# Storing a mixture-of-experts tile in conditional pieces, and alternating its first and further tiles

## What was changed

Three parts. A tile's store becomes four conditional stores of 32 rows, each made only when the tile's count of tokens exceeds its first row; the counts come from TensorE and ScalarE reads one into a register per tile. `out_rows` is filled with zeros beforehand by 18 DMAs of 2.9 MB that ScalarE issues during attention, eight in the score steps and ten in the stick-breaking steps. And the order of tiles is changed: 32 first ones, then a further one and a first one in turn, then three further ones; for this VectorE makes two list rounds per tile in the first 28 tiles.

```diff
-MORE_TILE = ALL_ROUNDS - FIRST_ROUNDS + 1
+MORE_TILE = (ALL_ROUNDS - FIRST_ROUNDS) // 2
+MORE_FROM = MORE_TILE + 4
+ORDER = [("first", e) for e in range(MORE_FROM)]
+for _i in range(N_MORE):
+    ORDER.append(("more", _i))
+    if MORE_FROM + _i < N_EXPERTS:
+        ORDER.append(("first", MORE_FROM + _i))
+PIECE = 32
+N_FILLS = 18
...
-            for n in range(4, N_EXPERTS + 1):
-                sp.wait_ge(up_full, n - 3)
-                load_gate_up(n, n - 1)
-                sp.wait_ge(down_full, 2 * (n - 3))
-                load_down(n, n - 1)
-
-            sp.wait_ge(more_expert_ready, 2)
-            for o in range(N_MORE):
-                n = N_EXPERTS + 1 + o
+            for i, (kind, o) in enumerate(ORDER):
+                n = i + 1
+                if n < 4:
+                    continue
+                if kind == "first":
+                    sp.wait_ge(up_full, n - 3)
+                    load_gate_up(n, o)
+                    sp.wait_ge(down_full, 2 * (n - 3))
+                    load_down(n, o)
+                    continue
+                if o == 0:
+                    sp.wait_ge(more_expert_ready, 2)
...
-            for e in range(N_EXPERTS):
-                gather(e, x_index[:, :, e:e + 1])
-            pool.wait_ge(more_ready, 1)
-            for o in range(N_MORE):
-                gather(N_EXPERTS + o, more_index[:, :, o:o + 1])
+            for n, (kind, o) in enumerate(ORDER):
+                if kind == "more" and o == 0:
+                    pool.wait_ge(more_ready, 1)
+                gather(n, (x_index if kind == "first" else more_index)[:, :, o:o + 1])
...
+            zeros = log_ms[:, 0:512]
+            fill_rows = (N_EXPERTS + N_MORE) * SLOTS * 2 // (P * N_FILLS)
+            out_halves = out_rows.rearrange("r (h c) -> (r h) c", h=2).rearrange("(f p r) c -> f p r c", f=N_FILLS, p=P)
+            n_fill = 0
+
+            def fill():
+
+                nonlocal n_fill
+                if n_fill == 0:
+                    act.wait_ge(zeros_ready, 1)
+                act.dma_start(out_halves[n_fill], zeros.unsqueeze(1).broadcast_to([P, fill_rows, 512])).then_inc(filled, 16)
+                n_fill += 1
...
                     qk.wait_full(act, step)
+                    if h % 4 == 3:
+                        fill()
...
                     rows, w, u = stick_rows(key), stick_width(key), stick_no[key]
+                    if n_fill < N_FILLS:
+                        fill()
...
                     i = key[0]
+                    if i == 0:
+                        act.wait_ge(filled, 16 * N_FILLS)
...
                     if c == 0 and n >= 2:
-                        act.wait_ge(out_rows_in[n % 2], 16 * (n // 2))
+                        act.wait_ge(out_rows_in[n % 2], 16 * SLOTS // PIECE * (n // 2))
...
                 act.wait_ge(out_taken, 2 * n + 2)
-                act.dma_start(out_rows[SLOTS * n:SLOTS * n + SLOTS, :], out_stage[:, n % 2, :]).then_inc(out_rows_in[n % 2], 16)
+                kind, o = ORDER[n]
+                o += N_EXPERTS if kind == "more" else 0
+                if n == 0:
+                    act.wait_ge(count_ready, 1)
+                if o == N_EXPERTS:
+                    act.wait_ge(count_ready, 2)
+                count = act.value_load(tile_count[0:1, o:o + 1], min_val=0, max_val=NT)
+                for i in range(SLOTS // PIECE):
+                    c0 = PIECE * i
+                    act.dma_start(out_rows[SLOTS * o + c0:SLOTS * o + c0 + PIECE, :], out_stage[c0:c0 + PIECE, n % 2, :],
+                                  cond=count > c0).then_inc(out_rows_in[n % 2], 16)
...
-                if FIRST_ROUNDS + n < ALL_ROUNDS:
-                    next_of_lists(FIRST_ROUNDS + n)
+                if n < MORE_TILE:
+                    next_of_lists(FIRST_ROUNDS + 2 * n)
+                    next_of_lists(FIRST_ROUNDS + 2 * n + 1)
                 if n == MORE_TILE:
                     more_indices()
```

More of the change, by code:

```diff
@@ L342, in build @@
         more_expert = la("more_expert", [1, 2, N_MORE], I32)
+        tile_count = la("tile_count", [1, N_EXPERTS + N_MORE], I32)
+        over_count = la("over_count", [N_EXPERTS, 4])
         y_slot = la("y_slot", [P, 5, TOP_K])
@@ L411, in build @@
         more_spread, more_ready, more_expert_ready = sem("more_spread"), sem("more_ready"), sem("more_expert_ready")
+        count_ready, zeros_ready, filled = sem("count_ready"), sem("zeros_ready"), sem("filled")
         y_index_ready, y_gate_ready = sem("y_index_ready"), sem("y_gate_ready")
@@ L897, in _ @@
             pool.wait_ge(x_index_ready, 1)
-            for e in range(N_EXPERTS):
-                gather(e, x_index[:, :, e:e + 1])
-            pool.wait_ge(more_ready, 1)
-            for o in range(N_MORE):
-                gather(N_EXPERTS + o, more_index[:, :, o:o + 1])
+            for n, (kind, o) in enumerate(ORDER):
+                if kind == "more" and o == 0:
+                    pool.wait_ge(more_ready, 1)
+                gather(n, (x_index if kind == "first" else more_index)[:, :, o:o + 1])
             pool.wait_ge(y_index_ready, 1)
             for i in range(2):
-                pool.wait_ge(out_rows_in[i], 16 * len(range(i, N_TILES, 2)))
+                pool.wait_ge(out_rows_in[i], 16 * SLOTS // PIECE * len(range(i, N_TILES, 2)))
             for i, (t, j) in enumerate(YS):
@@ L1608, in _ @@
                 n = tokens(t)[1]
-                ins = mm(bank[3][0:N_EXPERTS, 0:1], chosen[0:n, t, :], ones[0:n, 0:1], start=(t == 0), stop=(t == 4))
+                mm(bank[3][0:N_EXPERTS, 0:1], chosen[0:n, t, :], ones[0:n, 0:1], start=(t == 0), stop=(t == 4))
+            for t in range(5):
+                n = tokens(t)[1]
+                ins = mm(bank[3][0:1, 320:320 + N_EXPERTS], ones[0:n, 0:1], chosen[0:n, t, :], start=(t == 0), stop=(t == 4))
             ins.then_inc(more_full, 1)
@@ L1659, in more_tokens @@
                 ins.then_inc(more_spread, 1)
+                for q in range(4):
+                    mm(bank[3][0:1, 448:448 + N_MORE], over_count[:, q:q + 1], more_sel[:, q, :], start=(q == 0), stop=(q == 3))
                 for q in range(4):
@@ L1777, in _ @@
                         dve.wait_ge(rstd_ready, 1)
+                        v.memset(log_ms[:, 0:512], 0.0).then_inc(zeros_ready, 1)
                     else:
@@ L2053, in count_over @@
                 dve.wait_ge(more_full, 1)
+                v.tensor_copy(tile_count[:, 0:N_EXPERTS], bank[3][0:1, 320:320 + N_EXPERTS]).then_inc(count_ready, 1)
+                for q in range(4):
+                    v.tensor_scalar(over_count[:, q:q + 1], bank[3][0:N_EXPERTS, 0:1], -SLOTS * (q + 1.0), None, ALU.add)
                 for q in range(4):
@@ L2134, in more_indices @@
                 v.tensor_scalar(more_expert[:, 1, :], found, 0.0, None, ALU.is_lt).then_inc(more_expert_ready, 1)
+                v.tensor_copy(tile_count[:, N_EXPERTS:], bank[3][0:1, 448:448 + N_MORE]).then_inc(count_ready, 1)
             turn_slots(0)
```

## The computation

```python
s = jax.nn.sigmoid((t @ w_router[l]).astype(jnp.float32))
_, sel = lax.top_k(s + b_router[l], TOP_K)                 # 8 of 64 experts
g = jnp.take_along_axis(s, sel, axis=-1)
g = g / jnp.sum(g, axis=-1, keepdims=True) * ROUTED_SCALE
out = (jax.nn.silu(t @ w_s_gate[l]) * (t @ w_s_up[l])) @ w_s_down[l]
...
    a = jnp.einsum('nd,edf->nef', t, w_e_gate[l, es])      # d 1024, f 128
    u = jnp.einsum('nd,edf->nef', t, w_e_up[l, es])
    hid = jax.nn.silu(a) * u * gates[:, es, None]
    out = out + jnp.einsum('nef,efd->nd', hid, w_e_down[l, es])
```

## Baseline

| | |
|---|---|
| time, median of 3 runs | 1337.69 us (1331.93 to 1343.24) |
| the profiled execution: its time | 1341.63 us |
| its span | 1339.9 us |
| TensorE busy | 1132.2 us (84%) |
| VectorE, ScalarE, GpSimd busy | 654.1, 442.5, 611.2 us |
| moved by DMA | 275.08 MB, mean 205 GB/s |
| chain that ended last | TensorE 74%, VectorE 9%, issue 6%, ScalarE 4%, DMA 4% |

### Its profile

The page is one execution under the profiler, slowest core; times in us unless marked ns, Lnnn a source line. Parts: engine busy times, 40 slices in busy tenths (PEclk is TensorE's granted clock), DMA queues, the critical chain, the costliest instruction groups (busy, mean ns, idle before and its releaser), DMA issues.

```text
span 1339.9 us, 20803 instructions
## 1 busy us (share of the span) xinstructions
PE 1132.2 (84%) x7378; PEld 893.5 (67%) x7378; DVE 654.1 (49%) x1445; ACT 442.5 (33%) x970; POOL 611.2 (46%) x673
## 2 busy tenths in 40 slices
PE   5799998999899788888799989989889999999300
PEld 2498896776755555888577767777677778888200
DVE  2607890234155568346647844444443222222398
ACT  0723432333345467337512222222222222222110
POOL 4143433322410443000177766667666677775462
PEclk9799999999899889998989999999999999999755
DMA  7732327645300000331279999999999995322693
GB/s 260 233 88 69 90 81 243 198 139 161 102 2 1 17 1 1 128 134 54 69 264 387 401 402 369 370 371 402 400 396 394 399 388 199 111 96 95 227 367 103
DMA packets 133062, 275.08 MB, mean 205 GB/s; under 512 B 25916, under 2 KB 66040, under 8 KB 132704
## 3 DMA queue, kind: packets, MB, share of 16 engines
q1 hardware_dynamic: 90736, 169.66, 35.8%
q0 software_dynamic: 27968, 52.18, 11.6%
q10 hardware_dynamic: 14256, 51.91, 9.7%
HBM read 280.50 MB, written 63.85 MB: 257 GB/s over the span
## 4 chain that ended last, share of the span: by engine, by line
PE 74%; DVE 9%; issue 6%; ACT 4%; DMA 4%; POOL 2%; DVEq 0%; POOLq 0%; SPq 0%; ACTq 0%
PE bank L1677 26%; PE bank L1688 12%; PE bank L1236 6%; PE bank L1238 6%; PE bank L1237 6%; DVE acc L2175 4%; PE bank L1362 3%; PE bank L1438 2%; DMA w_stage<-in_w_ada 1%; PE bank L1262 1%; PE bank L1482 1%; ACT hf L958 1%; DMA x_slots<-h_rows,x_index 1%; PE bank L1462 1%; PE bank L1418 1%
## 5 line engine op out<-in xcount | busy, mean ns | idle before, releaser
L1677 PEld LDWEIGHTS bank<-x_t,w_gu 128*128 128x128 f32 x3168 | 375.4, 196 | 99.9 <-issue 97.7
L1677 PE MATMUL bank<-x_t,w_gu 128*128 128x128 f32 x3168 | 382.2, 280 | 42.9 <-issue 29.7
L890 POOL DMA_INDIRECT x_slots<-h_rows,x_index x256 | 255.9, 1000 | 177.7 <-issue 76.3
L1205 ACT COPY out_stage<-bank 128x512 f32<-128x512 f32 x198 | 115.9, 585 | 264.0 <-PE bank L1688 263.9
L1236 PE MATMUL bank<-h_hi,w_hi 128*128 128x288 f32 x608 | 184.7, 304 | 4.8 <-DVE h_lo L1746 2.0
L1688 PE MATMUL bank<-w_d,hid 128*128 128x512 f32 x396 | 186.2, 593 | 0.0
L1237 PE MATMUL bank<-h_lo,w_hi 128*128 128x288 f32 x608 | 180.7, 297 | 0.0
L1238 PE MATMUL bank<-h_hi,w_lo 128*128 128x288 f32 x608 | 180.6, 297 | 0.0
L2049 DVE TENSOR_TENSOR hid<-sg,bank 128x128 f32<-128x128 f32 x99 | 28.5, 288 | 300.3 <-PE bank L1677 296.6
L890 POOL DMA_INDIRECT x_slots<-h_rows,more_index x140 | 139.6, 997 | 51.7 <-issue 43.1
L2041 DVE STREAM_TRANSPOSE x_t<-x_slots 128x1024 f32<-128x1024 f32 x99 | 122.7, 1239 | 32.7 <-DMA x_slots<-h_rows,x_index 31.9
(11 more groups left out here) (315 smaller groups left out, 1418.7 us busy)
## 6 DMA issues: line engine op xcount, KB each, us to landing
w_gu<-in_w_e_gate SPq DMA_DIRECT2D x99, 512.0 KB
w_gu<-in_w_e_up SPq DMA_DIRECT2D x99, 512.0 KB
w_d<-in_w_e_down SPq DMA_DIRECT2D x99, 512.0 KB
out_rows<-out_stage ACTq DMA_DIRECT2D x99, 512.0 KB
w_stage<-in_w_ada SPq DMA_DIRECT2D x48, 512.0 KB, 6.0
w_stage<-in_w_in SPq DMA_DIRECT2D x29, 512.0 KB, 4.1
w_stage<-in_w_out SPq DMA_DIRECT2D x8, 512.0 KB, 4.3
x_slots<-h_rows,x_index POOLq DMA_INDIRECT x256
```

The costliest lines, as they stand in the source:

```text
L890: nc.gpsimd.indirect_dma_start(x_slots[:, n % 3, QUARTER * g:QUARTER * g + QUARTER], None, quarters, bass.IndirectOffsetOnAxis(ap=index[:, ...
L1205: nc.scalar.copy(out_stage[:, n % 2, 512 * c:512 * c + 512], bank[4 + 2 * (n % 2) + c][:, :])\
L1677: ins = mm(to, w_gu[:, s, m, k, :], x[:, :, k, :], start=(k == 0), stop=(k == KD - 1))
```

## A guess before measuring

Transfers were taken to bound the first 64 tiles, TensorE's pace the later ones. 36 us gained in the tiles, less 10 us lost (VectorE 5, fills 5), gave 1338 - 36 + 10 = 1312 us, range 1290 to 1336.

## Timing with the edit

Run time went up by 1.7%.

The changed kernel takes 1361.16 us (median of 10 runs, 1352.92 to 1366.79) against 1337.78 us of the kernel before in the same runs: a ratio of 1.0174, 95% interval 1.0144 to 1.0204. It is slower by 23 us, where a gain of 26 us was forecast. The two profiled executions took 1368.59 and 1341.63 us.

A forecast was written before the change was run, and what follows sets the result against it.

The forecast's parts named there:

- The step that failed: Zero fills during attention: 52 MB written while the channel is mostly idle, issued by ScalarE, some meeting weight loads; 5 us lost.
- The way to the other side: Fills of about 7.5 us hold ScalarE for a third of 135 us; kernel ends at 1347 us; slower by over 1%: 0.10.
- the full 36 us of the tiles: Tile stage: smaller stores and alternating order make about 534 us against some 570, 36 us less.
- the 5 us for VectorE: Second list round makes VectorE's tile 4.7 us, under the pace except in five tiles with gate work; 5 us lost.
- The eight fills in the score steps: Score stage: eight fills meet the weight loads there; counted within the 5 us taken for all fills.
- The forecast's 241 matmuls: Second-stage matmuls from 680 to 1040 us, four a tile, read as 60 tiles at about 6.0 us each.
- "Nothing is lost": Tile stage: ScalarE's register load and three more issues, 0.33 us a tile, cost nothing; it waits over 2 us for matmuls.

## Looking back

### Why the prediction was wrong: a held ScalarE

**The main cause.** The kernel became slower because ScalarE was held at the issue of the zero fills. It issued one fill of 2.9 MB at each of the first ten of the 30 stick-breaking steps. Before the change such a step took 2.5 us in the mean; the channel needs 7 to 8 us for a fill (it wrote 371 GB/s). The queue took two fills at once, and each further one only as an earlier one drained, so issues took 4.8 to 9.5 us, and each next exponential waited behind one. The 30 steps grew from 75.1 to 115.5 us. With nothing but the fills added to the old kernel they lasted 115.1 us and the kernel took 42.6 us more (1382.07 against 1339.51 us). With the same fills one step in three, they lasted 75.1 us and the kernel 1320.38 us; with all fills issued by the otherwise waiting SyncE, 73.9 us and 1327.16 us. The lower granted clock of TensorE in these steps (0.70 and 0.74) did not set their length: the issues of the third to the tenth fill end 7.6 us apart in the mean (384.1 to 437.3 us), the pace at which the fills drain.

**The step that failed.** The prediction set 52 MB of writes against a channel that is mostly idle during attention, added that ScalarE issues them, and took 5 us for both. Bytes against idle time was the wrong comparison. With room for two, the tenth fill is let in only when the eighth has drained: 63.9 us after the first was issued (373.4 to 437.3 us). The first ten exponentials had stood within 22.2 us before. The right term is the difference, some 41 us; by the prediction's own 7.5 us a fill it would have been 8 x 7.5 - 22 = 38 us. It measured 40.4 us in the steps. The tiles started 49.5 us late, and of the remaining 9 us 8.3 stood at the first exponential already. That part is scatter from one execution to the next as far as can be seen: three further kernels are the same program up to that point, and they reached it at 363.7, 369.6 and 370.4 us where the changed kernel took 374.0 us and the kernel before 365.7 us.

**The way to the other side was named, its cost about right, its chance too small.** The prediction's rival was this mechanism, ScalarE held by the queue for "a third of the 135 us" of all 18 fills, that is 45 us, where 40 to 43 us were measured. Its time, 1347 us, came out low because the full 36 us of the tiles were still taken off and the 5 us for VectorE were left out. The two rates that decide it, a step of about 2.5 us against 7.5 us for a fill, could both be had from the trace of before; how many fills the queue takes in could not. It had the mechanism as an exception; by these rates it was the rule. A chance of 0.10 for slower by over 1% was too little.

**The eight fills in the score steps.** They were expected to meet the weight loads. They stand in pairs, 25 to 32 us apart, and a pair is what the queue takes: in the changed kernel none of the eight issues took over 0.66 us. With all fills kept but the ten spread out, no issue at all passed 0.66 us.

**The tiles: 36 us less forecast, and 5 us of it lost again to VectorE; 21.4 us less measured (569.4 to 548.0 us).** The forecast put the first 32 tiles at 5.65 us, the next 22 at 5.4 and the last 45 at 5.2 us.

- The smaller stores were sized rightly. Stores fell from 51.9 to 23.1 MB (forecast about 22 MB for the first tiles). With pieces in the old order a loaded tile took 5.63 us instead of 6.01 (forecast 5.65). That kernel, with the fills where they cost nothing, took 1321.29 us, 17 us less than the 1338.73 us of the kernel before. (The forecast's 241 matmuls from 680 to 1040 us are 240 in its rows, some of them counted twice at borders, but its 6.0 us a tile holds.)
- The alternating order did what was forecast behind the 32nd tile. The next 22 tiles took 119.4 us, 5.43 us each, and the following 44 took 231.0 us, 5.25 us each.
- The second list round was sized too small. It was to leave VectorE under the pace except in five tiles with gate work, 5 us in all, which makes 186 us for the first 32 tiles. They took 197.2 us; the same 32 tiles with the same pieces and one list round took 183.1 us. By single tiles it is 7.6 us more in four tiles with gate work, where VectorE was busy 26.5 of 28 us, 3.4 at the tile where the further ones are addressed, 3.6 in the first, and nothing in the rest together. The kernel with one round was profiled in its fastest execution, so part of the 14 us may be scatter.
- So order and second round together gave nothing that the runs can show: alone they took 1338.53 against 1339.51 us (ratio 0.9999, 0.9966 to 1.0033), and on top of the pieces 1320.38 against 1321.29 us. By the traces the order gained 9 to 10 us behind the 32nd tile and the second round lost 13 to 19 us in front of it; with whole stores it was 13 gained and 7 lost. A new order without the second round was not run.

**What else was held to cost nothing.** ScalarE's four conditional issues and the register load did delay its activation: in the tiles of the changed kernel VectorE waited 76.3 us in 20 waits for it, a wait that stands neither in the kernel before nor in that with the new order and whole stores. The waits of that stretch in the kernel after (us in total, times, longest):

```profile
DVE hid L2097 <- PE bank L1724: 201.0, 60, 5.3
...
DVE hid L2097 <- ACT sg L1257: 76.3, 20, 4.7
...
PE bank L1724 <- DVE hid L2097: 9.8, 7, 1.7
```

VectorE had time for it: before the change it waited 296.6 us for TensorE at the same place. TensorE, which sets the pace in most tiles, waited 9.8 us for VectorE's product. With the new order and whole stores it waited 9.3 us, with pieces and one list round 0.7 us, so this wait came with the new order and its second round and not with the conditional issues. "Nothing is lost" held for the kernel's time as far as these waits show.

The Trainium skill, in "DMA: Bandwidth & Descriptors" under "Issuing engines are not separate DMA queues", says that transfers started by ScalarE, SyncE or GpSimd run on the same 16 DMA engines, and that starting them from several engines saves only the sequencer's time, usually small beside the transfer. The first half agrees with the runs: the 16 DMA engines were full with either issuer, at 380 GB/s with SyncE and 371 with ScalarE. "Usually small" does not hold here: the sequencer's time was as long as the transfer (4.8 to 9.5 us each, where a fill drains in 7 to 8), and moving it to an engine that waited anyway took the kernel from 1361 to 1327 us.

### What to carry to other kernels

Before putting large transfers into an engine's instruction stream, compare the rate at which that stream reaches them with the rate at which one drains, not the total with the idle channel. If a step is shorter than a transfer, spread the issues or give them to an engine that has nothing to do; here one line, every third step instead of every step, was worth 41 us. And when one part of a change needs another to pay for it, as the new order needed a second list round, price both: here the one gave back what the other gained, and the smaller stores were worth as much in the old order as in the new.

### What the runs showed of the hardware

- The issue of a DMA of 2.9 MB takes 0.5 to 1.1 us while fewer than two such are under way, but the third in close succession takes 3.8 to 8.1 us and later ones 3.0 to 9.5 us. From there on, the issuing engine runs at the pace of the drain, 7.4 us a fill in the median when SyncE issued all 18 in one row.
- The engine that is held finishes what it was given before (an activation at 427.96 us within the issue of 427.82 to 437.30) and starts nothing that stands behind the issue. The profile counts this neither as busy nor as a wait for a DMA: it is "issue" idle time (52.8 us in 9 waits), and the instruction is named by the sequencer's rows and, for 17.0% of the stretch from 376 to 440 us, by the chain that ended last.
- TensorE's granted clock was 0.70 and 0.74 in the two stretches of 40 us in which it waited behind ScalarE (busy 59% and 66% of the time), and 1.00 right after them, at 95% busy.
- Writes to HBM that kept the DMA engines full through all of the stick-breaking steps (28.1 MB in 74 us, 380 GB/s) did not lengthen them (73.9 against 75.1 us).
